# Expert weights stored and loaded as pairs of units: 2 MB transfers with rows of 16 KB, into a ring of ten places

## The chip, the cores and the metric

The kernel runs on one core of a Trainium2 chip (trn2). The metric is the device time of one execution in microseconds; less is better. The core has five engines that run beside one another, each with its own instruction stream: TensorE (PE), VectorE (DVE), ScalarE (ACT), GpSimd (POOL) and SyncE (SP), which here only issues DMAs. Sixteen DMA engines move data between HBM and SBUF. Engines and DMAs order themselves through semaphores.

## The reference

Two transformer blocks run one after the other on 256 tokens of width 1024, all in float32. The first mixes a gated linear recurrence, latent attention, cross-attention to a memory and a gated feed-forward. The second has dilated and differential attention with a feed-forward, then a gated recurrence (HGRN2) and a mixture of experts. What the change touches is the last part, the mixture: eight experts, each token goes to two.

```python
D_MODEL, SEQ, N_EXPERTS, TOP_K, D_FF_EXPERT = 1024, 256, 8, 2, 3584

def swiglu(u, w_gate, w_up, w_down):
    return (jax.nn.silu(u @ w_gate) * (u @ w_up)) @ w_down

def moe_swiglu(u, w_router, w_gate, w_up, w_down):
    t = u.reshape(B * S, D)
    logits = (t @ w_router).astype(F32)
    top_vals, top_idx = lax.top_k(logits, TOP_K)
    top_w = jax.nn.softmax(top_vals, axis=-1)
    gates = jnp.sum(jax.nn.one_hot(top_idx, N_EXPERTS, dtype=F32) * top_w[..., None], axis=1)
    out = jnp.zeros((B * S, D), F32)
    for e in range(N_EXPERTS):
        y = swiglu(t, w_gate[e], w_up[e], w_down[e]).astype(F32)
        out = out + gates[:, e:e + 1] * y
    return out
```

## The kernel before

All weights lie in HBM as **units**, `units_d[n]`, of 128 rows (one for each partition) of 8 KB, 1 MB in all. The weights ahead of the experts are the first `N_FIXED` units. Each expert has 42 (`E_UNITS`): seven column chunks `c` of 512, each with `gate` half 0 and 1, `up` half 0 and 1, and `down` half 0 and 1; the down units of a chunk come one chunk later, since they need its hidden values. That is `EXPERT_ORDER`, and also the order in which an expert's units lie in HBM. 8 x 42 = 336 units are streamed.

Experts are taken in five groups, `GROUPS = ((0, 1), (None, 2), (3, 4), (5, 6), (None, 7))`. A group has one narrow expert (64 token slots) and three of the five have a **wide** expert (128 slots) beside it; which expert takes which turn is decided by the router on the chip and read by SyncE (`order`, semaphore `ordered`).

A wide unit is split in two before use: ACT copies it to `wh` (float32r), counted in `hi_made`, and DVE writes the remainder to `wl`, counted in `lo_made`. Both have three slots (`SPLIT`). ACT's copy of the wide unit with index j waits for `unit_used`, that is until PE has used unit j - 3. PE multiplies with `wh` first and with `wl` at the end of the product (`split_product`). A narrow unit is used by PE in float32 straight from where it landed, counted in `narrow_gu`.

PE's order in a wide group is written out (`group` in the tensor block). For each chunk c: wide gate c (two halves), the transposes of the narrow chunk c-1, wide up c, wide down c-1, transposes, then the narrow passes `narrow_in(c, 0)` (gate and up, half 0) and `narrow_in(c, 1)`, and at the end `narrow_down(c-1, 0)` and `narrow_down(c-1, 1)`. The next chunk follows. In the rows L495, L497 and L504 are the wide products, L1408 and L1409 the narrow gate and up products, L1425 and L1426 the narrow down product, L1352 the gathering of the next group's tokens, L1394 and L1416 transposes. L2312 is ACT's copy to `wh`, L3533 DVE's subtraction to `wl`.

SyncE issues the loads in the order of the list `STREAM`. Position n goes to place (n - N_FIXED) modulo `RING` (9): seven places are `raw`, and two are the tensors `xn` and `x`, dead by then. Ahead of each load stands a wait until the unit that it overwrites has been used up (`freed`): `lo_made` for a wide unit, `narrow_gu` for a narrow one. Positions count from 0 for the first expert unit. The first seven come as the tail of the fixed weights (L1603, same loop as these), before the router has decided; from position 7 on the loads are those of L1643. In a chunk of a wide group the stream brings

- wide: the last half of up c, down c-1 (2), gate c+1 (2), the first half of up c+1,
- narrow: gate c half 0, up c half 0, gate c half 1, up c half 1, down c-1 (2).

## Time and profile before

| | us |
|---|---|
| median of 3 runs | 1735.1 (1733.96 to 1736.97) |
| profiled execution, whole | 1736.92 |
| its span, first to last instruction | 1735.1 |
| PE busy | 1633.8 (94%) |
| DVE busy | 1000.9 (58%) |
| ACT busy | 847.7 (49%) |
| in 384 + 37 + 37 loads of 1 MB: issue to landing, median | 14.0 / 15.0 / 15.1 |

The profile is of one execution. Its page cuts the span in 40 slices of 43.4 us and gives for each the busy share of every engine, PE's granted clock, and the share and rate of the DMA engines. Other views used here: the table by stretches (busy time of each engine between two points of time), the instructions in the order of time with what ended the idle time before them, the view of one source line, and the chain of work that ended last. A busy share is an average; PE's counts pipelined products, whose ends are modelled.

### The profile page before, as it was taken

What the parts mean: (1) busy time and instruction counts of PE and PEld (TensorE: products, weight loads), DVE (VectorE), ACT (ScalarE), POOL (GpSimd) and SP (SyncE); (2) the same over time, 40 slices, a digit from 0 to 9 for tenths busy, and PEclk for the clock granted to TensorE, in tenths of its full rate; (3) what the DMA queues carried; (4) which work ended last, traced back from release to release, by engine and by line L of the source; (5) the groups of instructions that cost most, each with busy time, mean ns of one, the idle gap of its engine ahead of it and who ended that gap; (6) DMA issues with size and microseconds to landing.
All of it is one profiled execution on the core that took longest, in us unless ns stands there. A gap on an engine that the chain in (4) does not pass through costs nothing.

```text
span 1735.1 us, 22075 instructions
## 1 busy us (share of the span) xinstructions
PE 1633.8 (94%) x8466; PEld 1178.0 (68%) x8466; DVE 1000.9 (58%) x1347; ACT 847.7 (49%) x1109; POOL 24.2 (1%) x31
## 2 busy tenths in 40 slices
PE   9989899999999999999989999887999989999886
PEld 7877788888878888898766666334665656566432
DVE  7986699847767885577576463004463644645000
ACT  6976677646656553566355353004453544444100
POOL 0000000000000000000000000000000000000000
PEclk9999999999999999999999999999999999999998
DMA  9332355544324555443259999999999999999996
GB/s 377 134 138 97 122 183 183 195 168 170 122 73 176 188 194 194 149 167 134 110 240 422 421 420 419 407 422 414 422 422 421 421 404 422 421 420 422 405 421 272
DMA packets 68940, 490.66 MB, mean 283 GB/s; under 512 B 7776, under 2 KB 8160, under 8 KB 9952
## 3 DMA queue, kind: packets, MB, share of 16 engines
q1 hardware_dynamic: 67248, 484.48, 69.9%
q0 software_dynamic: 1584, 4.72, 1.2%
q8 instruction: 70, 1.15, 0.3%
q14 instruction: 38, 0.31, 0.1%
HBM read 485.24 MB, written 3.93 MB: 282 GB/s over the span
## 4 chain that ended last, share of the span: by engine, by line
PE 68%; DMA 18%; DVE 7%; ACT 5%; issue 1%; POOL 0%; SPq 0%; ACTq 0%; DVEq 0%; POOLq 0%
DMA raw<-in_units 12%; PE ps L495 10%; PE ps L631 9%; PE ps L1408 9%; PE ps L504 8%; PE ps L497 8%; DMA x<-in_units 5%; PE ps L634 5%; PE ps L1425 4%; DVE wl L3533 2%; PE ps L515 2%; DVE wl L2518 1%; ACT wh L2312 1%; PE ps L935 1%; PE ps L936 1%
## 5 line engine op out<-in xcount | busy, mean ns | idle before, releaser
L2518 DVE TENSOR_TENSOR wl<-raw,wh 128x2048 fp32r<-128x2048 f32 x124 | 283.1, 2287 | 81.8 <-ACT wh L1677 81.5
L3533 DVE TENSOR_TENSOR wl<-raw,wh 128x2048 fp32r<-128x2048 f32 x97 | 221.8, 2290 | 171.7 <-ACT wh L2312 171.6
L1677 ACT ACTIVATE wh<-raw 128x2048 fp32r<-128x2048 f32 x125 | 238.4, 1913 | 70.1 <-PE ps L504 69.0
L2312 ACT ACTIVATE wh<-raw 128x2048 fp32r<-128x2048 f32 x96 | 183.7, 1917 | 122.1 <-PE ps L504 121.5
L1408 PE MATMUL ps<-raw,hT_f 128*64 128x512 f32 x424 | 198.0, 612 | 35.0 <-DMA raw<-in_units 33.3
L495 PE MATMUL ps<-wh,hT_both 128*128 128x512 f32 (+2 forms) x568 | 224.4, 397 | 6.3 <-DVE hT_both L2828 1.6
L497 PE MATMUL ps<-wh,hT_both 128*128 128x512 f32 (+2 forms) x568 | 216.8, 384 | 0.0
L1409 PE MATMUL ps<-raw,hT_f 128*64 128x512 f32 x416 | 196.6, 619 | 0.0
L631 PE MATMUL ps<-hT_both,wh 128*128 128x512 f32 x704 | 179.0, 396 | 2.7 <-DVE hT_both L2576 2.6
L1408 PEld LDWEIGHTS ps<-raw,hT_f 128*64 128x64 f32 x424 | 55.7, 140 | 149.4 <-issue 147.8
L504 PE MATMUL ps<-wl,hT_both 128*128 128x512 f32 (+2 forms) x568 | 151.1, 383 | 0.0
L631 PEld LDWEIGHTS ps<-hT_both,wh 128*128 128x128 f32 x704 | 127.4, 190 | 27.2 <-issue 3.0
L495 PE MATMUL ps<-wh,work_r 128*128 128x512 f32 x368 | 144.3, 392 | 0.0
L497 PE MATMUL ps<-wh,work_r 128*128 128x512 f32 x368 | 143.3, 389 | 0.0
L495 PEld LDWEIGHTS ps<-wh,hT_both 128*128 128x128 f32 x568 | 106.8, 188 | 44.4 <-issue 18.5
L3548 DVE TENSOR_TENSOR work<-work,ps 128x256 f32<-128x256 f32 x35 | 14.6, 417 | 192.5 <-ACT work L2331 192.5
L497 PEld LDWEIGHTS ps<-wh,hT_both 128*128 128x128 f32 x568 | 106.9, 188 | 18.6
L504 PEld LDWEIGHTS ps<-wl,hT_both 128*128 128x128 f32 x568 | 104.7, 188 | 21.0
L504 PE MATMUL ps<-wl,work_r 128*128 128x512 f32 x368 | 113.4, 389 | 0.0
L1425 PE MATMUL ps<-raw,work 128*64 128x512 f32 x232 | 105.8, 594 | 6.0 <-DVE work L3548 5.7
L2327 ACT ACTIVATE work<-ps 128x512 f32<-128x512 f32 x35 | 20.9, 597 | 176.6 <-PE ps L1409 176.6
L1426 PE MATMUL ps<-raw,work 128*64 128x512 f32 x232 | 105.9, 594 | 0.0
(502 smaller groups left out, 2612.4 us busy)
## 6 DMA issues: line engine op xcount, KB each, us to landing
raw<-in_units SPq DMA_DIRECT2D x384, 1024.0 KB, 14.0
xn<-in_units SPq DMA_DIRECT2D x37, 1024.0 KB, 15.0
x<-in_units SPq DMA_DIRECT2D x37, 1024.0 KB, 15.1
x<-in_x SPq DMA_DIRECT2D x2, 512.0 KB, 5.7
work<-in_lru_w SPq DMA_DIRECT2D x1, 1024.0 KB, 15.9
xn<-in_mem SPq DMA_DIRECT2D x1, 1024.0 KB, 15.4
out<-x POOLq DMA_DIRECT2D x2, 512.0 KB, 3.1
consts<-in_consts POOLq DMA_DIRECT2D x1, 768.0 KB, 4.7
```

Of the source, the lines that this page charges most:

```text
L495: nc.tensor.matmul(out, sh, mh, start=(first and j == 0), stop=False)
L497: nc.tensor.matmul(out, sl, mh, start=False, stop=False)
L504: ins = nc.tensor.matmul(out, sh, ml, start=False, stop=done)
L631: nc.tensor.matmul(out, w[0][:, k, cs], hT_both[:, :, k, :], start=(k == 0), stop=False)
L1408: nc.tensor.matmul(ps[0:M, 3, :], xs, g[:, k, :], start=first, stop=last_k, skip_group_check=True)
L1409: ins = nc.tensor.matmul(ps[M:P, 3, :], xs, u[:, k, :], start=first, stop=last_k, skip_group_check=True)
L1425: nc.tensor.matmul(ps[0:M, 7, :], h, w[:, k, 0:HALF], start=first, stop=last_k, skip_group_check=True)
L1426: ins = nc.tensor.matmul(ps[M:P, 7, :], h, w[:, k, HALF:D], start=first, stop=last_k, skip_group_check=True)
L1677: A(wh[:, n % SPLIT, :], raw[:, n % RAW, :], ACT.Copy).then_inc(sem("hi_made"), 1)
L2312: A(wh[:, (N_FIXED + j) % SPLIT, :], raw_at(n), ACT.Copy).then_inc(sem("hi_made"), 1)
L2518: V.tensor_tensor(wl[:, n % SPLIT, :], raw[:, n % RAW, :], wh[:, n % SPLIT, :].bitcast(F32), ALU.subtract).then_inc(sem("lo_made"), 1)
L3533: V.tensor_tensor(wl[:, s, :], raw_at(STREAM_AT[g, 0, EXPERT_ORDER[j]]), wh[:, s, :].bitcast(F32), ALU.subtract).then_inc(sem("lo_made"), 1)
```

## The change

Two units that follow each other in an expert's order (half 0 and half 1 of one matrix chunk) are laid side by side in HBM: the 2 MB of units 2k and 2k+1 hold 128 rows of 16 KB, the first 8 KB of a row from the one, the second from the other (`put_pair`). SyncE loads such a pair with one DMA and one semaphore. For that:

- The ring has ten places (`RING = RAW + 3`). Eight of them are `raw`, now one longer, with `xn` as its last part; the other two are the end of `work` and `x`, which now lie side by side in one tensor `work_and_x`. A pair always takes two places that touch.
- The first seven expert units and position 7 are still loaded one at a time (half rows of a pair). From position 8 (`FIRST_PAIR`) on there are 164 loads of a pair.
- The wait ahead of a pair is for both units that it overwrites, n - 10 and n - 9.
- The order of the stream changes, so that halves stand together: both halves of wide up c+1 now come in chunk c, and the narrow units come as gate, gate, up, up, down, down. In chunk c of a wide group: wide down c-1 (2), gate c+1 (2), up c+1 (2), narrow gate c (2), up c (2), down c-1 (2).
- `esg` and the tables of the router move out of `work` into a part of `consts`. The path for experts with more tokens than slots loads halves of pairs.

```diff
-RING = RAW + 2
+RING = RAW + 3
...
-STREAM = [(0, 0, _u) for _u in EXPERT_ORDER[:SPLIT]]
+NARROW_IN_PAIRS = []
+for _c in range(ECH + 1):
+    if _c < ECH:
+        NARROW_IN_PAIRS += [("gate", _c, 0), ("gate", _c, 1), ("up", _c, 0), ("up", _c, 1)]
+    if _c > 0:
+        NARROW_IN_PAIRS += [("down", _c - 1, 0), ("down", _c - 1, 1)]
+AHEAD = 4
+STREAM = [(0, 0, _u) for _u in EXPERT_ORDER[:AHEAD]]
 for _g, (_w, _) in enumerate(GROUPS):
     for _c in range(ECH):
-        _at = 6 * _c + (1 if _c == 0 else -2) + (2 if _c == 0 else 3)
+        _at = AHEAD if _c == 0 else 2 + 6 * _c
         _wide = EXPERT_ORDER[_at:_at + (4 if _c == 0 else 6)] if _w is not None else []
-        STREAM += [(_g, 0, _u) for _u in _wide] + [(_g, 1, _u) for _u in NARROW_ORDER if _u[1] == _c - (_u[0] == "down")]
+        STREAM += [(_g, 0, _u) for _u in _wide] + [(_g, 1, _u) for _u in NARROW_IN_PAIRS if _u[1] == _c - (_u[0] == "down")]
     if _g + 1 < NG and GROUPS[_g + 1][0] is not None:
-        STREAM += [(_g + 1, 0, _u) for _u in EXPERT_ORDER[:SPLIT]]
+        STREAM += [(_g + 1, 0, _u) for _u in EXPERT_ORDER[:AHEAD]]
...
-    x = sb("x", [TT, D])
-    xn = sb("xn", [TT, D])
-    work = sb("work", [WORK])
+    work_and_x = sb("work_and_x", [WORK + UNIT])
+    work = work_and_x[:, 0:WORK]
+    x = work_and_x[:, WORK:].rearrange("p (t d) -> p t d", t=TT)
...
-    raw = sb("raw", [RAW, UNIT])
+    raw = sb("raw", [RAW + 1, UNIT])
+    xn = raw[:, RAW, :].rearrange("p (t d) -> p t d", t=TT)
...
+    FIRST_PAIR = N_FIXED + RAW + 1
+    def signal_of(n):
+        return slot_of(n if n < FIRST_PAIR else n - (n - N_FIXED) % 2)
...
+    def raw_pair(n):
+        m = (n - N_FIXED) % RING
+        return raw[:, m:m + 2, :].rearrange("p a n -> p (a n)") if m < RAW else work_and_x[:, WORK - UNIT:]
...
-        for n in range(N_FIXED + RAW, N_UNITS):
+        sp_.wait_ge(*reached("hgrn_oT_ps", 4))
+        n = N_FIXED + RAW
+        sp_.dma_start(raw_at(n), of_pair(at[0] + RAW // 2, RAW % 2)).then_inc(raw_loaded[signal_of(n)], 16)
+        for n in range(FIRST_PAIR, N_UNITS, 2):
             g, narrow, what = STREAM[n - N_FIXED]
             if n - RING >= N_FIXED:
-                freed(n - RING)
-            elif n == N_FIXED + RAW:
-                sp_.wait_ge(*reached("hgrn_oT_ps", 4))
+                for overwritten in (n - RING, n - RING + 1):
+                    freed(overwritten)
             else:
                 sp_.wait_ge(sem("out_written"), 16 * TT)
                 sp_.wait_ge(sem("tokens_left"), 2)
-            sp_.dma_start(raw_at(n), units_d[at[GROUPS[g][narrow]] + UNIT_OF[what]]).then_inc(raw_loaded[slot_of(n)], 16)
+            sp_.dma_start(raw_pair(n), pairs_d[at[GROUPS[g][narrow]] + UNIT_OF[what] // 2]).then_inc(raw_loaded[signal_of(n)], 16)
```

The order on SyncE, chunk 2 of the first group. `gu` is the semaphore that narrow units in use are counted in, `lo_made` that of the wide ones; `xn`, `x` and `work_and_x` are places of the ring. Before, six loads of one unit (positions 26 to 31, the last two are shown) wait for `gu`; the seventh, position 32, waits for `lo_made` of wide up 2, half 1:

```order
98 L1643 ISA [waits gu]
99 L1643 DMA raw<-in_units 128x2048
100 L1643 ISA [waits gu]
101 L1643 DMA raw<-in_units 128x2048
102 L1643 ISA [waits lo_made]
103 L1643 DMA raw<-in_units 128x2048
```

After, the pair (26,27) itself waits for `lo_made` of wide up 2, half 1 (row 73); the pairs (28,29), (30,31) and (32,33), which wait for `gu`, stand behind it:

```order
71 L1683 ISA [waits lo_made]
72 L1683 DMA raw<-in_units 128x4096
73 L1683 ISA [waits lo_made]
74 L1683 DMA raw<-in_units 128x4096
75 L1683 ISA [waits gu]
76 L1683 DMA work_and_x<-in_units 128x4096
77 L1683 ISA [waits gu]
78 L1683 DMA raw<-in_units 128x4096
79 L1683 ISA [waits gu]
80 L1683 DMA raw<-in_units 128x4096
```

So the load that waits for the second half of a wide up has moved ahead of the loads that wait for narrow units.

PE at the end of chunk 1 of the first group, the narrow down of chunk 0 and after it wide gate 2, half 0. Before, the two halves of the down projection wait for two semaphores of loads:

```order
2840 L1425 MATMUL ps<-raw,work 64x512 [waits hid,raw_loaded6]
2841 L1426 MATMUL ps<-raw,work 64x512
2842 L1425 MATMUL ps<-raw,work 64x512
2843 L1426 MATMUL ps<-raw,work 64x512
2844 L1425 MATMUL ps<-raw,work 64x512 [waits hid,raw_loaded0]
2845 L1426 MATMUL ps<-raw,work 64x512
2846 L1425 MATMUL ps<-raw,work 64x512
2847 L1426 MATMUL ps<-raw,work 64x512
2848 L495 MATMUL ps<-wh,hT_both 128x512 [waits hi_made,gate_silu]
```

After, the order is the same, and both halves wait for the one semaphore of their pair:

```order
2840 L1454 MATMUL ps<-raw,work_and_x 64x512 [waits hid,raw_loaded5]
2841 L1455 MATMUL ps<-raw,work_and_x 64x512
2842 L1454 MATMUL ps<-raw,work_and_x 64x512
2843 L1455 MATMUL ps<-raw,work_and_x 64x512
2844 L1454 MATMUL ps<-raw,work_and_x 64x512 [waits hid,raw_loaded5]
2845 L1455 MATMUL ps<-raw,work_and_x 64x512
2846 L1454 MATMUL ps<-raw,work_and_x 64x512
2847 L1455 MATMUL ps<-raw,work_and_x 64x512
2848 L524 MATMUL ps<-wh,hT_both 128x512 [waits hi_made,gate_silu]
```

Nothing has moved on PE; what moved is the wait for the second half of the narrow down, which is now that for a pair.

## Rows read from the trace of the kernel before

**Rows 1.** The page: PE, clock, DMA share and rate in 40 slices.

```profile
PE   9989899999999999999989999887999989999886
DMA  9332355544324555443259999999999999999996
GB/s 377 134 138 97 122 183 183 195 168 170 122 73 176 188 194 194 149 167 134 110 240 422 421 420 419 407 422 414 422 422 421 421 404 422 421 420 422 405 421 272
```

**Rows 2.** By stretches: stretch, its length, each engine's busy us, clock, DMA share, rate.

```profile
core 0: us, PE busy (x) PEld busy (x) DVE busy (x) ACT busy (x) POOL busy (x), PEclk, DMA share, GB/s
1100.00:1200.00 100.00, 81.13 (x373) 31.52 (x370) 14.73 (x33) 14.95 (x26) 0.36 (x2) 0.97 1.01 421
1500.00:1600.00 100.00, 97.26 (x440) 63.58 (x439) 54.73 (x34) 48.07 (x37) 2.24 (x1) 0.98 1.01 421
```

**Rows 3.** In order of time, from 926.98: start us, us, engine, line, operation [idle before <-releaser].

```profile
926.98 0.59 PE L1425 MATMUL ps<-raw,work 128*64 128x512 f32 x1
...
930.54 0.50 PE L495 MATMUL ps<-wh,hT_both 128*128 128x512 f32 x1
...
932.49 1.07 PE L504 MATMUL ps<-wl,hT_both 128*128 128x512 f32 x4
...
933.66 1.92 ACT L2312 ACTIVATE wh<-raw 128x2048 fp32r<-128x2048 f32 x1 [4.24 <-PE ps L504]
...
935.61 2.29 DVE L3533 TENSOR_TENSOR wl<-raw,wh 128x2048 fp32r<-128x2048 f32 x1 [11.37 <-ACT wh L2312]
```

**Rows 4.** In order of time, PE alone, from 948.35.

```profile
948.35 0.61 PE L1408 MATMUL ps<-raw,hT_f 128*64 128x512 f32 x1 [0.26 <-DMA raw<-in_units]
...
953.32 0.61 PE L1408 MATMUL ps<-raw,hT_f 128*64 128x512 f32 x1 [1.31 <-DMA raw<-in_units]
...
956.77 0.59 PE L1425 MATMUL ps<-raw,work 128*64 128x512 f32 x1
```

**Rows 5.** View of the loads' line L1643, from 930 to 1070 us.

```profile
L1643 SPq DMA_DIRECT2D raw<-in_units x42: 332/333/730, 930.8 to 1068.7; - x42
...
DMA to landing us min/median/max: 12.9/15.0/19.9
```

**Rows 6.** View of line L1603 (loads of fixed units, 1 MB), from 300 to 700 us.

```profile
L1603 SPq DMA_DIRECT2D raw<-in_units x63: 332/333/333, 302.4 to 699.4; - x63
...
DMA to landing us min/median/max: 4.7/4.8/6.4
```

**Rows 7.** By stretches: one with 4,000 B rows in it, one of 8 KB rows.

```profile
14.10:15.90 1.80, 1.80 (x9) 0.97 (x8) 1.19 (x1) 0.00 (x0) 0.00 (x0) 1.00 1.03 429
...
1010.00:1040.00 30.00, 28.59 (x134) 18.24 (x132) 15.87 (x10) 13.59 (x11) 0.00 (x0) 1.00 1.02 422
```

**Rows 8.** The chain that ended last, from 938.07: start us, us, what.

```profile
938.07 15.11 DMA raw<-in_units
953.32 0.61 PE ps L1408
```

**Rows 9.** In order of time, PE, the last narrow down before a wide group.

```profile
1409.13 0.61 PE L1425 MATMUL ps<-raw,work 128*64 128x512 f32 x1 [1.39 <-DVE work L3548]
```

**Rows 10.** In order of time, PE, before the last product.

```profile
1720.71 0.66 PE L1416 MATMUL ps<-consts,work 128*128 128x128 f32 x4
1722.38 0.61 PE L1425 MATMUL ps<-raw,work 128*64 128x512 f32 x1 [1.02 <-DVE work L3548]
```

**Rows 11.** View of line L1643 from 1703 us: the last load.

```profile
L1643 SPq DMA_DIRECT2D raw<-in_units x1: 332/332/332, 1703.4 to 1703.4; - x1
...
DMA to landing us min/median/max: 19.0/19.0/19.0
```

**Rows 12.** In order of time, PE from 1213.02.

```profile
1213.02 0.61 PE L1408 MATMUL ps<-xn,hT_f 128*64 128x512 f32 x1 [1.58 <-DMA x<-in_units]
...
1214.08 1.06 PE L1408 MATMUL ps<-xn,hT_f 128*64 128x512 f32 x1
1214.93 1.06 PE L1408 MATMUL ps<-xn,hT_f 128*64 128x512 f32 x1
```

**Rows 13.** By stretches: the 3.4 us after that wait, with the granted clock.

```profile
1213.70:1217.10 3.40, 3.40 (x10) 1.19 (x8) 3.40 (x2) 0.00 (x0) 0.00 (x0) 0.50 1.02 426
```

More of the change, by code:

```diff
@@ L409, in build @@
     logitsT = work[0:NE, 12992:12992 + S]
-    rcmp = [area(12288 + 128 * i, TT * NE * NE) for i in range(2)]
-    slots = area(11776, NE + OVER + 2, TT)
-    places = area(11828, NE + OVER, TT)
-    gates = area(11876, NE + OVER, TT)
-    by_turn = area(11924, NE, NE)
-    place_of, gate_of = area(11988, TT, NE), area(12004, TT, NE)
-    load_of, turn_of, in_turn_of = area(12020, NE), area(12028, NE), area(12036, NE)
+    rcmp = [routing_area(HALF + 128 * i, TT * NE * NE) for i in range(2)]
+    slots = routing_area(768, NE + OVER + 2, TT)
+    places = routing_area(820, NE + OVER, TT)
+    gates = routing_area(868, NE + OVER, TT)
+    by_turn = routing_area(916, NE, NE)
+    place_of, gate_of = routing_area(980, TT, NE), routing_area(996, TT, NE)
+    load_of, turn_of, in_turn_of = routing_area(1012, NE), routing_area(1020, NE), routing_area(1028, NE)
     order = sb("order", [NE], I32)
@@ L1617, in _, with of_pair @@
                 sp_.dma_start(rows[:], rows_d.partition_broadcast(P)).then_inc(sem("rows_loaded"), 16)
-        assert (N_FIXED + RAW - head) % RAW == 0 and all(u[:2] == (0, 0) for u in STREAM[:RAW])
-        with nc.sync.Fori(0, (N_FIXED + RAW - head) // RAW) as g:
+        pairs_d = units_d.rearrange("(a b) p n -> a (b p n)", b=2).rearrange("a (p m) -> a p m", p=P)
+        def of_pair(pair, half):
+            return pairs_d[pair][:, half * UNIT:(half + 1) * UNIT]
+        assert (N_FIXED - head) % RAW == 0 and STREAM[:RAW + 1] == [(0, 0, u) for u in EXPERT_ORDER[:RAW + 1]]
+        with nc.sync.Fori(0, (N_FIXED - head) // RAW) as g:
             for j in range(RAW):
@@ L1622, in _ @@
                 load(None, head + j, units_d[g * RAW + (head + j)])
+        for n in range(N_FIXED, N_FIXED + RAW):
+            sp_.wait_ge(sem("lo_made"), n - RAW + 1)
+            load(None, n, of_pair(n // 2, n % 2))
         def freed(n):
@@ L1632, in _ @@
         sp_.wait_ge(sem("ordered"), 1)
-        at = [nc.sync.value_load(order[0:1, s:s + 1], min_val=N_FIXED, max_val=N_FIXED + (NE - 1) * E_UNITS) for s in range(NE)]
-        for n in range(N_FIXED + RAW, N_UNITS):
+        at = [nc.sync.value_load(order[0:1, s:s + 1], min_val=N_FIXED // 2, max_val=(N_FIXED + (NE - 1) * E_UNITS) // 2) for s in range(NE)]
+        sp_.wait_ge(*reached("hgrn_oT_ps", 4))
+        n = N_FIXED + RAW
+        sp_.dma_start(raw_at(n), of_pair(at[0] + RAW // 2, RAW % 2)).then_inc(raw_loaded[signal_of(n)], 16)
+        for n in range(FIRST_PAIR, N_UNITS, 2):
             g, narrow, what = STREAM[n - N_FIXED]
+            assert what[2] == 0 and STREAM[n + 1 - N_FIXED] == (g, narrow, (what[0], what[1], 1))
             if n - RING >= N_FIXED:
-                freed(n - RING)
-            elif n == N_FIXED + RAW:
-                sp_.wait_ge(*reached("hgrn_oT_ps", 4))
+                for overwritten in (n - RING, n - RING + 1):
+                    freed(overwritten)
             else:
@@ L3733, in put, with put_pair @@
         units[n, :, 0:m.shape[1]] = m
+    def put_pair(n, m):
+        units[n:n + 2].reshape(P, 2, UNIT)[:, :, :] = np.stack(m, axis=1)
     def by_columns(at, w):
```

63 lines of the change are left out of this document (39 added, 24 removed).

## The prediction

> **What bounds the kernel now.** I read the 40 slices first. From slice 22 to the last but one, the second half of the span, the DMA share is at 9 tenths and the rate stands at 404 to 422 GB/s, while between the first and slice 21 it is 73 to 195: this is where the 336 expert units of 1 MB stream [rows 1]. The table by stretches says it more sharply: the DMA engines are busy all the time (1.01 to 1.02), in stretches with a wide expert and in those without (1100 to 1200) [rows 2]. But PE is busy too: 97.3% where there is a wide expert (1500 to 1600), 81% where there is none. So the stream sets the time, with PE close behind. At 422 GB/s a unit takes 1.0486 MB / 422 = 2.485 us, and a chunk of a wide group (12 units) 29.8 us. The steps of PE give the same period: the down projection of the narrow expert begins at 926.98 in one chunk [rows 3] and at 956.77 in the next [rows 4], 29.79 us apart. Inside that chunk PE waits 0.26 + 1.31 us for a DMA [rows 4], so PE alone would need about 28.2 us.
>
> The second thing to read is how far ahead the loads are issued. From 930 to 1070 us they take 12.9 to 19.9 us from issue to landing [rows 5], though one alone in the queue takes 4.8 [rows 6]. The rest is queue: at least 12.9 - 4.8 = 8 us, three units or more, always stand ahead of a new one. That depth is what keeps the DMA engines busy, and the change touches it.
>
> **Part 1: wider rows.** 329 units are still to be streamed. The change makes 164 of their loads twice as large, with rows of 16 KB. No row shows such a load. Bounds: at one end nothing changes. At the other, the nearest row is a stretch in which a 500 KB load with rows of 4,000 B runs among 8 KB rows: 429 GB/s, against 422 in a stretch of 8 KB rows alone [rows 7]. Halving rows does not slow the stream there, so the cost of a row is small or overlapped; in the other direction I allow the distance seen between such stretches (422 to 429), that is up to 0.04 us a unit, or 13 us. I take half, 2.465 us a unit: 329 x 0.020 = **-6.6 us**. The Trainium skill (DMA: Bandwidth & Descriptors, section Measured) gives 341 GB/s for a 1 MB transfer and 425 for 16 MB and advises batching; and its ceiling of 435 GB/s would make the estimate 329 x (2.485 - 2.41) = 25 us at the most. The trace disagrees with the 341 for queued transfers: 1 MB ones run at 422 here [rows 7].
>
> **Part 2: a load now waits for what can only come later.** This is the heavy term. Call the units of the stream by position. After the change a wide chunk c brings, in this order: wide down c-1 (2), wide gate c+1 (2), wide up c+1 (2), narrow gate c (2), narrow up c (2), narrow down c-1 (2). In chunk 1 these are 12 to 23. The ring has ten places, so pair (26,27) overwrites (16,17), both halves of wide up 2, and waits until DVE has read both (lo_made). The second half can't be read early: `wh` has three slots, so ACT copies that unit only after PE has used wide gate 2, half 0; and PE's order, unchanged, puts the narrow down projection of chunk 0 before that product. Its weights are pair (22,23). So the load of (26,27) is issued only after (22,23) has landed and been worked through, and by then only (24,25) is still ahead in the queue. The free places of (18,19) and (20,21) don't help: SyncE issues in order, and those loads stand behind the waiting one. Before the change the last half of wide up 2 came at position 23, behind the narrow units, and was overwritten by 32: nine units were in flight then.
>
> The hole, step by step, from the landing of (22,23): 0.14 us to PE's start (938.07 + 15.11 = 953.18 against 953.32) [rows 4, 8]; narrow down, both halves, 930.54 - 926.98 = 3.56; then from the first wide product to the issue of the load that waits for it 938.07 - 930.54 = 7.53, in which lie the product, ACT's copy (from 933.66) and DVE's subtraction (from 935.61) [rows 3, 8]. Together 11.2. The load then starts on an empty queue: 4.8 us for 1 MB [rows 6] and one unit more for 2 MB, 7.27. It lands at 18.5; had the queue been fed, it would have landed at 4 x 2.465 = 9.9. **Hole 8.6 us**, and the stretch from one narrow down pair to the next becomes 29.6 + 8.6 = 38.2 us. PE has 28.2 us of work in it, so it does not set it. It happens at the end of chunks 1 to 5 of each of the three wide groups (in the last of these the blocked pair is the wide down of chunk 6): 15 x 8.6 = **+129 us**.
>
> At the end of chunk 0 the same holds in another form: wide up 1 is overwritten ten positions later by wide up 2. From the landing of the narrow up pair: 0.14, both narrow passes 2 x 3.45 = 6.9 [rows 4], 7.53 as above: 14.6, and landing at 21.9 against 6 x 2.465 = 14.8. 3 x 7.1 = **+21 us**. At the hand-over into a wide group six units are ahead, 14.8 us, less 2.4 for restarting an empty queue, against 11.2: covered, and in the hand-over from wide to wide, where PE begins the narrow down late [rows 9], I count 1 us.
>
> **Part 3: the rest.** A pair lands as a whole, so PE sees the first unit up to 2.5 us later, and the narrow passes need two pairs where they needed two units. In the wide chunks this lies inside the holes. In the narrow-only groups a chunk has 14.8 us of DMA and 6.9 + 3.56 us of PE, and all is freed as soon as it is used: no hole. At the very end it shows: the last unit lands at 1703.4 + 19.0 = 1722.4 [rows 11], PE starts the last narrow down at 1722.38 [rows 10] and ends at about 1726. Afterwards both halves of the last down come at once, with the narrow passes, the down before it and the transposes (1.7 us from 1720.71) still in front: 6.3 us instead of 3.6, **+3 us**. PE's clock: after a wait of 1.58 us the granted clock falls to 0.50, the 1.2 GHz level, for 3.4 us, in which the narrow products come 0.85 us apart instead of 0.43 [rows 12, 13], 1.7 us lost. Longer waits will be frequent (7 us before each narrow gate pass). Most of it lands before another wait and costs nothing. At the three chunks 0 it is on the path, and in some of the 15 holes it may reach the narrow down: **+8 us**. The single load of position 7, the moved tensors (`x`, `esg`, the routing tables) and the fewer DMA issues (0.33 us each [rows 5], on a SyncE that waits for places) I cost at nothing: sizes stay, and none is late where the stream waits.
>
> **Sum** on the profiled execution (span 1735.1, 1736.9 with what lies around it; the median of the runs is 1735.1): -6.6 + 129 + 21 + 1 + 3 + 8 = +155. Predicted 1735.1 + 155 = **1890 us**.
>
> **Rivals.**
> - *The queue stays fed.* If the blocked load were issued three units (7.3 us) earlier than I work out, the hole is nearly gone, and wider rows alone remain: 1735.1 - 7 + 3 = 1731, down to 1725 with the whole 13 us of Part 1. For it: the queue ahead, over 8 us from 930 to 1070 [rows 5], and the ring is larger by one. Against it: the order on PE and three slots of `wh`, neither of which moves. It decides at the point where the gap between landing and issue, 11.2 us, is less than the queue ahead minus restart, 4.9 - 2.4 = 2.5 us. Chance 5%. The rule of the Trainium skill that larger transfers are faster (DMA: Bandwidth & Descriptors, Rules for kernel authors) would end here, at 1735.1 - 25 + 3 = 1713 by its ceiling; the trace shows queued loads already at 422, with no fixed cost left to spread.
> - *The holes come but are shallow*, for instance because PE reaches the narrow down pair late with work in stock and a part of the 7.53 us overlaps: half of Part 2, 1735.1 + 80 = 1815. Chance 5%. Against it: each step of the chain waits for the one before.
> - *The holes are deeper.* The half clock falls on narrow down and the wide product in each of them (15 x 1.7 = 25 us) and rows of 16 KB give nothing or lose (7 to 15): 1735.1 + 155 + 35 = 1925. For it: after a wait of 2.8 us or so the half clock follows often. Chance 10%.
> - *Rows are cut to 8 KB by the hardware*, so that Part 1 does not happen: 1897, inside the forecast's own range.
>
> **How the numbers follow.** Forecast 80%, with its own range of 1865 to 1915 (15 and 3 holes with +/-0.6 us each, Part 1 from 0 to 13, clock from 0 to 15). The range to be given leaves out the fed queue and the shallow holes, and reaches towards the deep ones: 1858 to 1925. Faster by over 0.2% (about what a measurement of this kernel can tell from no change) 4%, within 2%, slower 94%.
>
> **What would show it.** In the profile of the changed kernel the DMA digits of the second half should no longer be all 9 but fall to 7 or 8 in the wide groups, to 320 to 350 GB/s (12 units in 38 us are 330), and stay at 420 in the narrow-only groups. SyncE's waits for DVE's `wl` should have about 15 long ones. Issue to landing should fall to about 7 us for the pair behind each hole. PE should wait some 7 us for a DMA before each narrow gate pass, and its busy share in wide groups fall from 97% to some 75%. Wrong would be the whole chain if pair (26,27) were issued before pair (22,23) had landed; Part 1 is wrong if the fed stretches don't exceed 422 GB/s.

## The result and the profile after

The changed kernel takes **1967.6 us** (median of 4 runs, 1965.9 to 1973.0) against 1734.5 us before (4 runs beside it): ratio 1.1335, 95% interval 1.1321 to 1.1350. The forecast was 1890, with a range up to 1925: the direction was right, the loss of 233 us is half as large again as the 155 foreseen. The profiled execution has a span of 1971.2 us, 236 more than the 1735.1 of before, and I account for those 236.

The page of the changed kernel, the same four lines as [rows 1] with PE's clock:

```profile
PE   9988999999999999987777778877777877777886
PEclk9999999999999999998888889998888888888899
DMA  9422455443355544328766799987666977667996
GB/s 358 150 86 107 171 192 182 162 168 108 113 188 191 193 160 161 129 68 346 310 256 260 294 385 427 427 333 315 265 256 282 392 323 298 256 256 298 387 428 273
```

Up to slice 17 it is the picture of before, but for slices that are 6 us longer. Then come the wide groups, with a DMA share of 6 to 8 tenths and mostly 256 to 346 GB/s; where only a narrow expert streams (slices 24 to 26, and the last but one) stand 9 tenths and 385 to 428. PE's clock has gone down in the wide groups too. By stretches (columns as in [rows 2]): a narrow-only one, a wide one, and the 8 us before the load of pair (50,51):

```profile
1200.00:1260.00 60.00, 50.36 (x228) 17.78 (x226) 2.94 (x11) 4.10 (x10) 0.36 (x2) 0.97 1.00 427
...
1345.00:1388.00 43.00, 30.47 (x128) 18.39 (x127) 16.90 (x19) 13.21 (x10) 0.00 (x0) 0.84 0.71 293
...
1031.00:1039.00 8.00, 8.00 (x39) 5.99 (x36) 1.97 (x1) 3.11 (x2) 0.00 (x0) 1.00 0.00 0
```

The last row is a hole from inside: for 8 us the DMA engines move nothing (0.00, 0 GB/s), while PE is busy all the time, with the work on which the next load waits. In the wide stretch PE is busy for 71% of the time, against 97% in [rows 2].

SyncE's own waits tell who holds it up. The view of SyncE's waits, first of before from 880 to 1740 us, then of after from 880 to 1960 us, the whole expert stream each time (how long in all, how often, the longest):

```profile
SPq L1643 <- DVE wl L3533: 378.2, 123, 6.8
```

```profile
SPq L1667 <- DVE wl L3579: 727.2, 62, 28.6
```

Before, SyncE waited often and shortly; now it waits less often for the same thing, 28.6 us at the longest, and the queue behind it runs empty in that time.

The best view is the chain that ended last. It passes through the holes, and the same loop comes back again and again in the wide groups. One turn of it in the changed kernel (start us, us, what; in the places left out stand more products of the lines shown, L526, which goes with L524, and the issues by SyncE):

```profile
1394.93 20.71 DMA raw<-in_units
1415.77 1.08 PE ps L1437
1416.89 0.81 PE ps L1437
...
1419.33 0.41 PE ps L1437
...
1424.48 0.41 PE ps L1454
...
1427.91 0.43 PE ps L524
1429.95 0.92 PE ps L533 x4
1430.95 1.93 ACT wh L2358
1432.90 2.30 DVE wl L3579
1437.14 20.77 DMA raw<-in_units
1458.04 1.09 PE ps L1437
```

L1437 is the narrow gate product, L1454 the narrow down, L524 and L533 the first wide one, L2358 and L3579 the copies of wide up by ACT and DVE. The DMA in this loop is the pair of narrow **up**, not the narrow down from which my prediction started. It is issued 1.7 us after the pair that waited (four pairs are issued in a row when the wait ends), lands as the fourth of them, and its landing starts the narrow passes.

Where the pair (26,27) was issued against the landing of (22,23), the first hole of chunks 1 to 5, is read from the view of the loads' line, one load at a time, (22,23) first:

```profile
L1683 SPq DMA_DIRECT2D raw<-in_units x1: 333/333/333, 922.4 to 922.4; - x1
...
DMA to landing us min/median/max: 16.9/16.9/16.9
```

```profile
L1683 SPq DMA_DIRECT2D raw<-in_units x1: 333/333/333, 954.2 to 954.2; - x1
...
DMA to landing us min/median/max: 7.5/7.5/7.5
```

(22,23) landed at 922.4 + 16.9 = 939.3 us, and (26,27) was issued at 954.2, on an empty queue.

I went through all 164 pair loads in this way, and compared them with the loads of before:

| Term, profiled executions | Forecast | Measured |
|---|---|---|
| the fed stream, a unit | 2.465, -6.6 us | 2.446 (a pair 4.89), -12.8 us |
| holes in chunks 1 to 5 | 15 x 8.6 = +129 | 15 x 13.3 = +200 |
| holes at the chunks 0 | 3 x 7.1 = +21 | 8.1 + 8.8 + 11.2 = +28 |
| hand-overs | +1 | 4.5 + 5.0 + 6.0 = +15 |
| small delays of single landings | - | 19.6 against 18.0, +2 |
| after the last landing | +3 | 16.05 against 12.6, +3.4 |
| half clock, beside the above | +8 | in the holes |
| sum | +155 | +236 |

### The profile page after: what moved, and what is told of

Read it like the earlier page. It is cut to its first block, busy times and chain, and to the rows that moved or that the text cites. A ratio compares the mean times of both kernels' runs of the same rounds, so it can differ in the third digit from the quotient of the medians.

```text
span 1971.2 us, 21724 instructions
## 1 busy us (share of the span) xinstructions
PE 1679.2 (85%) x8466; PEld 1189.0 (60%) x8466; DVE 1000.8 (51%) x1347; ACT 845.5 (43%) x1109; POOL 27.8 (1%) x31
## 4 chain that ended last, share of the span: by engine, by line
PE 58%; DMA 26%; DVE 7%; ACT 5%; issue 2%; SPq 1%; POOL 0%; ACTq 0%; DVEq 0%; POOLq 0%
DMA raw<-in_units 19%; PE ps L1437 13%; PE ps L660 8%; DMA work_and_x<-in_units 7%; PE ps L524 6%; PE ps L533 5%; PE ps L526 5%; PE ps L1454 5%; PE ps L663 4%; DVE wl L3579 2%; ACT wh L2358 2%; PE ps L544 1%; DVE wl L2564 1%; SPq L1683 1%; PE ps L964 1%
## 5 line engine op out<-in xcount | busy, mean ns | idle before, releaser
L3579 DVE TENSOR_TENSOR wl<-raw,wh 128x2048 fp32r<-128x2048 f32 x102 | 232.1, 2291 | 379.7 <-ACT wh L2358 379.7
L1437 PE MATMUL ps<-raw,hT_f 128*64 128x512 f32 x416 | 230.8, 714 | 187.3 <-DMA raw<-in_units 128.4
L2564 DVE TENSOR_TENSOR wl<-raw,wh 128x2048 fp32r<-128x2048 f32 x124 | 283.2, 2287 | 81.8 <-ACT wh L1723 81.5
L1723 ACT ACTIVATE wh<-raw 128x2048 fp32r<-128x2048 f32 x125 | 238.4, 1913 | 70.1 <-PE ps L533 68.9
L2358 ACT ACTIVATE wh<-raw 128x2048 fp32r<-128x2048 f32 x101 | 191.8, 1913 | 175.9 <-PE ps L533 112.2
L1437 PEld LDWEIGHTS ps<-raw,hT_f 128*64 128x64 f32 x416 | 64.7, 164 | 327.6 <-issue 327.6
L1438 PE MATMUL ps<-raw,hT_f 128*64 128x512 f32 x448 | 241.6, 697 | 0.0
L524 PE MATMUL ps<-wh,hT_both 128*128 128x512 f32 (+2 forms) x568 | 224.4, 397 | 6.3 <-DVE hT_both L2874 1.6
L526 PE MATMUL ps<-wh,hT_both 128*128 128x512 f32 (+2 forms) x568 | 216.8, 384 | 0.0
L2373 ACT ACTIVATE work_and_x<-ps 128x512 f32<-128x512 f32 x35 | 20.9, 598 | 331.7 <-PE ps L1438 331.7
L533 PE MATMUL ps<-wl,hT_both 128*128 128x512 f32 (+2 forms) x568 | 151.1, 383 | 0.0
L524 PE MATMUL ps<-wh,work_r 128*128 128x512 f32 x368 | 144.3, 392 | 0.0
L526 PE MATMUL ps<-wh,work_r 128*128 128x512 f32 x368 | 143.3, 389 | 0.0
L524 PEld LDWEIGHTS ps<-wh,hT_both 128*128 128x128 f32 x568 | 106.8, 188 | 44.4 <-issue 20.1
L526 PEld LDWEIGHTS ps<-wh,hT_both 128*128 128x128 f32 x568 | 106.9, 188 | 18.6
L533 PEld LDWEIGHTS ps<-wl,hT_both 128*128 128x128 f32 x568 | 104.7, 188 | 21.0
L533 PE MATMUL ps<-wl,work_r 128*128 128x512 f32 x368 | 113.4, 389 | 0.0
L3594 DVE TENSOR_TENSOR work_and_x<-work_and_x,ps 128x256 f32<-128x256 f32 x35 | 14.6, 418 | 193.4 <-ACT work_and_x L2377 193.4
L1454 PE MATMUL ps<-raw,work_and_x 128*64 128x512 f32 x232 | 106.4, 602 | 3.1 <-DMA raw<-in_units 2.1
L1437 PE MATMUL ps<-work_and_x,hT_f 128*64 128x512 f32 x144 | 73.8, 667 | 40.2 <-DMA raw<-in_units 40.2
```

The costliest lines, as they stand in the source:

```text
L524: nc.tensor.matmul(out, sh, mh, start=(first and j == 0), stop=False)
L526: nc.tensor.matmul(out, sl, mh, start=False, stop=False)
L533: ins = nc.tensor.matmul(out, sh, ml, start=False, stop=done)
L1437: nc.tensor.matmul(ps[0:M, 3, :], xs, g[:, k, :], start=first, stop=last_k, skip_group_check=True)
L1438: ins = nc.tensor.matmul(ps[M:P, 3, :], xs, u[:, k, :], start=first, stop=last_k, skip_group_check=True)
L1454: nc.tensor.matmul(ps[0:M, 7, :], h, w[:, k, 0:HALF], start=first, stop=last_k, skip_group_check=True)
```

## The experiments

The median of before beside these runs was 1736.0 to 1737.4 us. Lines named are those of each kernel's own page.

**Is it the order or the pair?** (e1) The kernel before with only the order of the stream changed:

```diff
-        STREAM += ... [(_g, 1, _u) for _u in NARROW_ORDER if _u[1] == _c - (_u[0] == "down")]
+        STREAM += ... [(_g, 1, _u) for _u in NARROW_IN_PAIRS if _u[1] == _c - (_u[0] == "down")]
...
-    _at = 6 * _c + (1 if _c == 0 else -2) + (2 if _c == 0 else 3)
+    _at = AHEAD if _c == 0 else 2 + 6 * _c
```

> The kernel before, with its 1 MB loads, its ring of nine and its one wait for each load, but with the order of the stream taken from the changed kernel (in a wide chunk: wide down, wide gate, wide up, then the narrow units). My theory is that this order makes the holes: a load that overwrites the second half of a wide up can only be issued once PE is past the narrow down, whose weights are near the end of the queue. With nine places that load stands one position further forward than in the changed kernel, with about as little left in the queue behind it: about 15 holes of 9 to 13 us and 3 to 5 us at the chunks 0 and hand-overs, so 1890 to 1960 us, 1930 likeliest. The rival, that the pairs themselves do it (two units of 1 MB behind one semaphore, a double wait for two places, rows of 16 KB), expects 1735, within 10 us.

Measured: **1920.8 us**, ratio 1.1072 (1.1054 to 1.1090). The order alone costs 184 us of the 233. Its page shows the same picture, in a kernel without a single pair:

```profile
DMA  9422455543255544335777789988776987767997
GB/s 363 158 88 88 176 192 181 197 154 115 84 196 180 195 154 172 136 111 219 295 331 326 317 322 417 421 352 337 330 328 272 366 349 318 297 263 316 407 422 280
```

The load at the place of the hole lands 12.6 us after the one before it (mean of 15) instead of 2.5, so the holes are 10.1 us deep; with pairs they are 13.3. What the pairs, with their ring of ten, add is thus 3.2 us a hole. From the landing of narrow down to the issue it is 13.0 us here and 15.3 with pairs, since the narrow passes can begin with half 0 of gate and up where units travel singly (PE began them 2.35 us before the last half of narrow up landed), and have to wait for both halves where pairs do (they begin 0.13 us behind the landing); and a restart takes 4.9 us less the 2.48 of a fed unit here, 7.9 less 4.89 with pairs, 0.6 more.

**Do the holes go when the pair that is read last stands last?** (e2) The changed kernel with wide up moved behind the narrow units of its chunk, all but that of the very first chunk:

```diff
-        STREAM += [(_g, 0, _u) for _u in _wide] + [(_g, 1, _u) for _u in NARROW_IN_PAIRS if ...]
+        _last = [_u for _u in _wide if _u[0] == "up" and (_g, _c) != (0, 0)]
+        STREAM += [(_g, 0, _u) for _u in _wide if _u not in _last]
+        STREAM += [(_g, 1, _u) for _u in NARROW_IN_PAIRS if ...] + [(_g, 0, _u) for _u in _last]
```

> The changed kernel with all its pairs, rows of 16 KB and ten places, but with each pair of a wide up moved behind the narrow units of its chunk (all but that of the very first chunk, which the first eight fixed places tie down). My theory: the pair that overwrites a wide up then waits for a thing that PE has passed by the time that the queue still holds three pairs, so the holes are gone but one, and the faster fed stream stays: 1967 - 200 (15 holes) - 20 (two of three at the chunks 0) - 15 (hand-overs) = 1732, 1722 to 1745. The rival, that a pair as such starves the queue, expects over 1850.

Measured: **1776.7 us**, ratio 1.0235 (1.0221 to 1.0249). The rival (over 1850) is out, but I was 45 us too low. Twelve of the 15 holes are gone; three remain, one in each wide group, of 10.8, 10.2 and 9.8 us. They are of another kind. The timeline at one of them (start us, us, engine, line, operation, idle before and who ended it):

```profile
988.23 0.59 PE L1465 MATMUL ps<-consts,work_and_x 128*128 128x4 f32 x4
990.89 0.33 SPq L1685 DMA_DIRECT2D work_and_x<-in_units  x1
998.31 1.91 ACT L2360 ACTIVATE wh<-raw 128x2048 fp32r<-128x2048 f32 x1 [10.99 <-DMA raw<-in_units]
1000.13 0.16 ACT L2401 ACTIVATE junk<-ps 128x8 f32<-128x8 f32 x1
...
1000.43 1.09 PE L1425 MATMUL ps<-consts,work_and_x 128*128 128x128 f32 x4 [11.62 <-ACT junk L2401]
```

In chunk 3 ACT has to read a small result (L2401, 0.16 us) out of a PSUM bank that PE wants next. In ACT's program that read stands behind the copy of wide up 4, and this unit is now the last of its chunk: ACT waits 11.0 us for its load, PE 11.6 us for ACT, the narrow passes start late and the queue runs dry. This coupling was there in the changed kernel too (a wait of 4.44 us for the same read at 1012 us). It cost nothing there, since PE waited another 6.71 us for narrow up behind it.

**Is that the reason?** (e7) The same kernel, with the small read ahead of the copy:

```diff
                     for what, half in (("gate", 0), ("gate", 1), ("up", 0)) if c < ECH - 1 else ():
+                        if c == 3 and what == "up":
+                            rows_of_slots_read()
                         hi(UNIT_OF[what, c + 1, half])
```

> The kernel with the wide up last (1776.7 us), and on ACT, in chunk 3 of the wide groups, the copy of the slots' rows (both_rows_and_gates) is done before the copy of wide up 4 into wh and not behind it. My theory: three of the holes left there (landings 15.7, 15.0 and 14.7 us apart instead of 4.9, together 31 us) come from ACT's queue: PE waits 11.6 us for the rows' bank, ACT holds it back since it waits 11.0 us for the load of wide up 4, which is last in its chunk. So 1776.7 - 31 = 1746 (1740 to 1752). The rival, that PE would wait there for the load anyway, expects 1776 within 5. It remains slower than before by a hole of 9 us at the first chunk, about 12 us at the three hand-overs and a longer tail of 6 us, less 13 us from the faster stream.

Measured: **1744.0 us**, ratio 1.0049 (1.0036 to 1.0063). PE's waits for that read, over the whole stream, first without and then with the edit:

```profile
PE ps L1425 <- ACT junk L2401: 37.2, 3, 12.8
```

```profile
PE ps L1425 <- ACT junk L2381: 1.2, 3, 0.4
```

All 15 holes are gone now. What keeps this kernel above the one before, in spite of the faster stream, is a hole of 8.1 us in chunk 0 of the first group, three of 3.1 to 3.7 us at the hand-overs, and 17.2 us from the last landing to the end where it was 12.6.

**Where does the chain of a hole begin?** (e5) The changed kernel without half of the products of narrow gate and up:

```diff
-                for k in range(4):
+                for k in range(2):
                     xs = hTh_f[:, 4 * half + k, P:P + M]
-                    first, last_k = half == 0 and k == 0, half == 1 and k == 3
+                    first, last_k = half == 0 and k == 0, half == 1 and k == 1
```

> The changed kernel without half of the products of the narrow gate and up (two of four in each pass); all loads stay. It tells where the chain of a hole begins. My theory after the trace: at the landing of the narrow up pair, since the narrow passes can only begin then and the narrow down stands behind them. Without half of them the chain loses 3.4 to 4.2 us, each of 15 holes shrinks by that until the narrow down pair, which lands 4.9 us after the up pair, sets it (8.45 - 4.9 = 3.5 at most), and three at the chunks 0 by up to 4.2: 15 x 3.5 + 3 x 4 = 64, so 1967 - 64 = 1903 (1895 to 1920). The rival, as my prediction had it, that the chain begins at the landing of the narrow down pair, expects no change at the 15 and about -12 at the three: 1955.

Measured: **1900.8 us**, ratio 1.0951 (1.0934 to 1.0969), 67 less. From the landing of narrow up to the issue of the waiting load it is now 17.0 us (mean of 15) instead of 20.4, and from the landing of narrow down 12.1 instead of 15.3; the smallest is 11.22, as long as the chain of my prediction (0.14 + 3.56 + 7.53). There PE began the narrow down 0.10 us after its landing. In 12 of the 15 chunks it began it 0.3 to 1.7 us after the landing, and the passes of gate and up still set the end. So even with half the products the landing of narrow down sets it in three chunks at most, and with all of them in none.

**Is the half clock on the path?** (e4, e6, e9) The changed kernel, in which PE runs products of no use (128x256, into the bank that the next product clears) while it waits before the narrow gate:

```diff
+KEEP = 16
...
                 if not wide and c == 0:
                     pe.wait_ge(sem("bank7_free"), 6 * g + 2)
+                if wide:
+                    keep_running(3, KEEP)
                 narrow_in(c, 0)
```

> The changed kernel with 16 products of 128x512 more (of no use to the result, into a bank that the next product clears) ahead of the first narrow gate pass of each chunk of the wide groups, where PE otherwise stands idle for 6.7 us and then runs the narrow passes at the half clock. They fill 16 x 0.22 to 0.43 us of a wait that is 6.7 us long. My theory: the chain from the landing of the narrow up pair to the next issue contains the narrow passes, 8.45 us at the half clock and 6.9 at the full one, so each of 15 holes shrinks by some 1.5 us and three by 1.7: 1967 - 28 = 1940 (1930 to 1950). The rival, that the clock costs nothing since PE waits anyway, expects 1967 within 4 us.

Measured: **1968.9 us**, ratio 1.1335: no change. Read by the total alone, that would have been the end of the theory. Hole by hole it is not. The 16 products are 128x256 and took 7.1 us, while PE's waits at this place are between 6.7 and 13.7 us long in chunks 1 to 5, and between 2.8 and 4.4 us in the chunks 0. (The 8.6 us in the expectation of e6 below is that of chunk 3, where they took 8.7 to 9.2: there the half clock, which follows the wait for the read of ACT, fell on them, 0.77 to 0.81 granted.) In the chunks 3 of the three groups PE finished them too late, and began the narrow gate 1.9 to 2.4 us after its weights, and so it did in the three chunks 0 (1.4 to 3.8 us); in nine it stood idle for 5.6 to 7.1 us behind them and ran the passes at the half clock; and in the other three (idle 0.8 to 2.0 us) the passes took the 6.9 us of the full clock and the chain was 18.2 us. So I fitted the number to the wait of each chunk:

```diff
+KEEP = (4, 12, 21, 8, 21, 22, 10)
...
+                    keep_running(3, KEEP[c])
```

> As e4_keep_clock, whose 16 products took 8.6 us where the waits of PE are 2.8 to 13.7 us long by the chunk: too many in some chunks, where PE was late, and too few in others, where it idled for 4 us more. Here their number goes by the wait of each chunk in the trace of the changed kernel (4, 12, 21, 8, 21, 22 and 10 in chunks 0 to 6). My theory: the narrow passes then take 6.9 instead of 8.45 us and the 15 holes shrink by 1.5 us each, the three at the chunks 0 by up to 1.7: 1967.6 - 25 = 1942 (1935 to 1952). The rival, that the half clock isn't on the path, expects 1967 within 4.

Measured: **1958.1 us**, ratio 1.1272 (1.1254 to 1.1289), 9.5 less where I expected 25. The three holes of the chunks 3 and the three at the chunks 0 behaved as foreseen (18.2 us, and 14.7, where the prediction had 14.6); the other twelve still had 2.4 to 4.8 us of idle time left and the half clock after it. With more products there:

```diff
-KEEP = (4, 12, 21, 8, 21, 22, 10)
+KEEP = (4, 17, 27, 8, 28, 27, 10)
```

> As e6_keep_fitted, with more products where PE still idled 2.4 to 4.8 us before the narrow gate pass (17, 27, 28 and 27 in chunks 1, 2, 4 and 5). In e4 and e6 the narrow passes took 6.9 us in the six chunks where the idle time left was 0.8 to 2.0 us, and 8.2 to 9.9 where it was 1.7 us (once, with other work late) to 7 us; the chain from the landing of the narrow up pair to the issue was 18.2 us in those and 19.5 to 21.2 in the others. My theory: now nearly all 15 are at 18.2 instead of the 20.4 of the changed kernel, so 15 x 2.2 + 3 x 2 = 39 us less than 1967.6: 1929 (1925 to 1942). The rival, that the half clock is not on the path and the gain of e6 has another cause, expects it at 1958, within 4.

Measured: **1934.0 us**, ratio 1.1143 (1.1126 to 1.1160), 33.6 less than the changed kernel. Now 14 of 15 chains are 18.2 us long. One turn of the loop, to be held against that above:

```profile
1378.90 20.63 DMA raw<-in_units
1399.53 0.14 issue
1399.66 0.61 PE ps L1438
...
1406.75 0.39 PE ps L1455
...
1410.19 0.43 PE ps L525
...
1413.23 1.93 ACT wh L2361
1415.17 2.30 DVE wl L3582
...
1419.41 20.64 DMA raw<-in_units
```

From the landing at 1399.53 to the first wide product (L525) it is 10.66 us here, and 1427.91 - 1415.64 = 12.27 in the loop shown above; over the 15 chunks 10.6 in 14 of them, against 12.0 to 13.5 in the changed kernel. The half clock cost 20.42 - 18.28 = 2.14 us a hole (difference of the means of 15), in stretches where PE is idle for 29% of the time.

**Does the size of the transfer do anything else?** (e3, e8) The changed kernel, then the kernel with wide up last and the small read first, each with a pair loaded by two DMAs of half a row:

```diff
-            sp_.dma_start(raw_pair(n), pairs_d[at[...] + UNIT_OF[what] // 2]).then_inc(...)
+            for half in range(2):
+                sp_.dma_start(raw_at(n + half), of_pair(at[...] + UNIT_OF[what] // 2, half)).then_inc(...)
```

> The changed kernel with each pair loaded by two DMAs of 1 MB with rows of 8 KB on the pair's one semaphore; order, places and waits stay. My theory: the holes stay as they are, and the stream between them goes at 2.484 instead of 2.446 us a unit, which in the holes' sections only the units count that are in front of the chain (8 of 12): 1967.6 + 8 to 12 = 1977. The rival, that a transfer of 2 MB makes the holes (its landing as a whole, its restart of 7.7 us), expects under 1950.

Measured: **1976.1 us**, ratio 1.1385 (1.1368 to 1.1403), 8.5 more. The 15 holes are still there, 12.8 us deep. The 2 MB transfer doesn't make them.

> The kernel e7_up_last_rows_first, with each pair loaded by two DMAs of 1 MB with rows of 8 KB (half of each 16 KB row) on the pair's one semaphore; order, places and waits stay. My theory: 16 KB rows give 2.446 us a unit and 8 KB rows 2.484, so this kernel is 164 x 2 x 0.038 = 12.5 us slower than e7, 8 to 14. The rival, that the rate comes from something else than the row, or that PE sets the pace of the fed stretches, expects no difference, within 3 us.

Measured: **1754.8 us**, ratio 1.0104 (1.0089 to 1.0120), 10.8 us slower than with whole rows. The same stretch (1500 to 1530 us) of both, first whole rows, then half ones:

```profile
1500.00:1530.00 30.00, 29.59 (x140) 19.75 (x139) 17.08 (x18) 14.07 (x13) 0.55 (x1) 1.00 1.01 427
```

```profile
1500.00:1530.00 30.00, 29.18 (x140) 19.48 (x138) 16.41 (x17) 13.41 (x11) 0.55 (x1) 1.00 1.01 421
```

So wider rows and larger transfers do bring something once the queue is fed: 0.6%. (By the 435 GB/s of the Trainium skill, DMA: Bandwidth & Descriptors, section Where 436 GB/s comes from, I had estimated 25 us at the most; it is 10.8.) Rows of 16 KB and transfers of 2 MB were changed together here, and which of them brings it wasn't told apart.

**Can the order be mended so far that the gain shows?** (e10, e11, e12) Three steps, each on the kernel before it. First, PE computes the second narrow pass of chunk 6 ahead of the wide down, and runs six products of no use before the last narrow gate:

```diff
+                narrow_in(c, 1)
                 if wide and c == ECH - 1:
                     pe.wait_ge(sem("expert_hid"), ECH * (h + 1))
                     for half in range(2):
                         wide_down(c, half)
-                narrow_in(c, 1)
```

> The kernel e7_up_last_rows_first (1744.0 us) with two changes on PE: in chunk 6 of a wide group the second narrow pass comes before the two wide down units and not behind them, and six products of no use are run in the last wait, before the last narrow gate pass. My theory: at the hand-overs the first pair of the next group waits for the second half of narrow gate 6, which PE reads only after wide down 6; with the order turned it is issued some 7 us earlier, and the holes there (3.1 and 1.4, 3.7, 3.7 us, with what follows them 12 us) go; the last passes run at the full clock, 1.8 us less. So 1744 - 14 = 1730 (1727 to 1736), 0.2 to 0.5% faster than before. The rival, that PE has become the bound at the hand-overs (gather and wide down stand there), expects 1742.

Measured: **1739.5 us**, ratio 1.0021 (1.0012 to 1.0030): 4.5 less, not 14. The waiting pair is issued earlier, and the first hole of a hand-over goes (8.0, 8.6 and 8.6 us between two landings before, now 4.9), but the pair behind it comes late (7.0, 7.3 and 7.0 us; 6.3, 4.9 and 4.9 before at these places). Of the 3.6 us between the two profiled executions 2.5 lie ahead of the last landing and 1.1 behind it; what each of the two edits gave wasn't told apart.

Second, wide gate 1 ahead of the narrow passes of chunk 0:

```diff
                     wide_turned(c)
+                    if c == 0:
+                        pe.wait_ge(sem("gate_silu"), ECH * h + 1)
+                        wide_in("gate", 1)
```

(and the gate left out where it stood; ACT and DVE read the second half of wide up 1 at the end of chunk 0 instead of at the start of chunk 1).

> The kernel e10_narrow_before_down, and in the wide groups PE computes wide gate 1 ahead of the narrow passes of chunk 0 and not behind them, and ACT and DVE read the second half of wide up 1 at once after it. My theory: the first hole (8.1 us, position 16, in the first group) waits for the read of wide up 1, which waits for wide gate 1 behind the narrow passes; PE stands idle 4.8 us there for a DMA, so the gate can go into that wait, and the hole goes: 8 us less than e10, 1722. The rival, that the narrow passes then come later by the gate's 7.6 us less the idle time and the hole moves to the load that waits for narrow gate 0, expects no more than 3 us.

Measured: **1733.7 us**, ratio 0.9991 (0.9982 to 1.0000), 5.8 less than e10. The hole of 8.0 us at position 16 is gone, and in the fourth group one of 3.2 us has come at position 226, where e10 had none. Third, the early gate in the first group alone, and the last transposes between two halves of a narrow down:

```diff
-                    if c == 0:
+                    if g == 0 and c == 0:
...
                     for half in range(2):
+                        if g == NG - 1 and c == ECH - 1 and half == 1:
+                            narrow_turned(ECH - 1)
                         narrow_down(c - 1, half)
```

> The kernel e11_gate_one_early (1733.7 us), but with the early wide gate 1 in the first group alone, and at the very end with the last transposes between the two halves of the last but one narrow down instead of behind both. My theory: in e11 the hole of the first group went (8 us), but in the third and fourth group, where e10 had none at that place, the load at position 226 came late (landings 8.1 us apart) and that at 142 by 0.8; without the early gate there these 4 us are gained, and at the end ACT and DVE work during a narrow down half, 1.0 us: 1729 (1727 to 1733), 0.2 to 0.5% faster than before. The rival, that the two kernels' other small delays make the 4 us up again since PE is the bound there (it has 28.2 us of work in 29.4), expects 1733 to 1735.

Measured: **1729.0 us** (1726.8 to 1729.8) against 1737.4 beside it, ratio **0.9953** (0.9939 to 0.9967). This version is 0.5% faster than the kernel before. Which of its two edits brought how much of the last 4.7 us wasn't told apart. Its page:

```profile
PE   9989899999999999999989999888999999999987
DMA  9432355544324555444259999999999999999996
GB/s 378 137 138 98 123 178 189 196 171 171 123 74 171 192 178 197 165 157 137 99 237 428 427 427 428 409 426 410 424 429 427 428 404 428 428 427 428 409 425 257
```

Its last load lands at 1710.4 us of the profiled execution, before the change at 1722.5, and from there to the end it takes 14.6 us instead of 12.6.

## Why the prediction was right, and where it fell short

**Right: the mechanism of Part 2.** Pair (22,23) landed at 939.3 us, and pair (26,27) was issued at 954.2; the same at every one of the 15 places and the three chunks 0. The order of the stream makes the holes (e1), and moving one pair of it takes them away (e2, e7). Of the rivals, the fed queue and the shallow holes fall with that; rows cut to 8 KB fall with e8 against e7; the deeper holes are what happened, but not as I had described them. I had the half clock fall on the narrow down and the wide product, and the wider rows bring nothing. In the 15 holes it fell on narrow gate and up products alone, and the rows did bring something.

**Wrong: the size of the hole, 13.3 us instead of 8.6.** These 15 x 4.7 = 71 us are most of the 81 that the forecast was off by. The step that failed is the first of the chain: "from the landing of (22,23): 0.14 us to PE's start". It was read from a place in the kernel before where PE stood waiting, but for a load of narrow up (position 32, before L1408 [rows 8]), and was carried over to narrow down. In the starved kernel PE doesn't wait before narrow down. It is still in the narrow gate and up, which could begin only when the pair before it, narrow up, had landed. The measured chain, as means of 15, starts at that landing: 0.13 + 9.16 of narrow passes + 3.54 + 7.58 = 20.4 us, and the issue comes 15.3 us after the landing of narrow down, which is 5.1 us behind. That is 4.06 us more than my 11.2. Of these, 2.14 are the half clock (by e9), and 1.92 would be there at the full clock as well. The restart from an empty queue took 7.9 us instead of 7.27, and here lie the other 0.6. I had used the right chain at the chunks 0, where I started from the narrow up; there I was off by 1.0, 1.7 and 4.1 us (8.1, 8.8 and 11.2 against 7.1). I had priced the half clock there as a term of its own (2.0 us each by e9), and the last of the three took 8.8 us to restart. What the prediction lacked at the other 15 was the same question once more: which of two landings ends last, after the work that hangs on each?

A check on this: a turn of the loop is 7.9 us for the first pair after the hole, 3 x 4.89 until narrow up lands as the fourth, and 20.4 of chain, 43.0 us. Measured from one narrow up to the next: 43.0 (mean of twelve). I had 38.2.

**Wrong: the clock as a term of its own.** I had 8 us, "most of it lands before another wait and costs nothing". By the chains of e9 it is 15 x 2.14 and 6 at the chunks 0, 38 us, of which the total gave back 33.6, because the passes at the half clock are themselves the beginning of the chain. My third rival put 25 us on the clock, the better size, though on the wrong products.

**Wrong: the hand-overs, 15 us instead of 1.** I reckoned six units ahead against a chain of 11.2 us. The load that waits there waits for narrow gate 6, half 1, which PE reads behind the two wide down units; e10 shows that the order of PE sets the issue of that load, but only a third of the 14 us that I expected came back, and a part of that at the tail.

**Half right: Part 1.** -12.8 us instead of -6.6, the upper end of my bounds; the row of 429 GB/s [rows 7] was the better guide than the middle. **Right: the size of the tail**, 3.4 us for 3; its steps were not checked one by one.

**The signs I named.** DMA digits of 7 or 8 and 320 to 350 GB/s: they are 6 to 8, and 256 to 346. PE busy 75% in wide groups: 71%. Issue to landing about 7 us for the pair behind a hole: 7.5 to 8.9, where [rows 5] had 12.9 at the least. Waits of 7 us before the narrow gate: 6.7 to 13.7.

What is left open: whether the row or the size of the transfer brings the 0.6%, what limits the hand-overs after e10, and why a restart takes now 7.5 and now 8.9 us.

## What to carry to other kernels

In a ring that is issued in order, the places don't tell how deep the queue is. When a waiting load is released, only those loads are still in flight that stand in the stream behind the last one which the engines had to work through first (here one pair behind narrow down, in a ring of ten places). So put the units in the stream in the order in which their places come free, and check that order again for each engine that reads them, since a trifle behind a waiting copy (here 0.16 us on ACT) can starve PE and then the queue. When you cost a chain that a change brings about, don't take its start from a trace in which the queue was full: follow each input of the waiting step to its own landing, and take the latest. And where the total of an experiment doesn't move, look at it place by place before the theory is given up: e4 had the effect in three chunks of 15, and paid for it in three others and in the three chunks 0.

## What the runs showed of the hardware

A load on an empty queue took 4.8 us for 1 MB and 7.5 to 8.9 us, 7.9 in the mean, for 2 MB. In a fed queue pairs of 2 MB with rows of 16 KB landed 4.89 us apart, 427 to 429 GB/s, and single ones of 1 MB with rows of 8 KB 2.48 us apart, 421 to 422. The Trainium skill (DMA: Bandwidth & Descriptors, section Where 436 GB/s comes from) has loads from HBM bound at about 358 GB/s; its section Measured gives that as the share when both cores of an HBM domain stream. Here one core alone reads from HBM at up to 429, and the measurement decides.

PE fell to the half clock (0.53 granted in the 3.4 us from 1019.90 us of the changed kernel, products 0.85 us apart instead of 0.43) in every one of the 15 chunks with a hole, after idle times of 6.7 to 13.7 us. The half clock lasted so long that the two narrow passes took 8.4 to 9.9 us instead of 6.9. In e9 the passes ran at the full clock in 14 of 15 chunks, after idle times of 0.2 to 2.1 us with products of no use before them, and at half in the fifteenth, after 2.2 us; and in the kernel before there is a wait of 1.58 us with the half clock behind it [rows 12]. On the other side stand a wait of 3.48 us in the kernel before (to 1129.89 us) and one of 3.55 us in e6, behind products of no use (to the narrow gate of chunk 0 of the fourth group), both with 1.00 granted after them. So the length of a wait of 1.6 to 3.6 us didn't tell here whether the clock would hold.
